# A hybrid diffusion trunk on one Trainium2 core: input projection and attention mixer A in one block instead of three

## The chip, the cores and the metric

The kernel runs on one core of one Trainium2 chip. The core has five engines that run side by side and wait for each other through semaphores: TensorE (PE in the profile; its weight loads are PEld), VectorE (DVE), ScalarE (ACT), GpSimd (POOL) and SyncE (SP), which issues nearly all the DMAs. The metric is device time of one launch in microseconds (us); lower is better.

## What is computed

Two transformer-like layers (`DEPTH` = 2) over 128 prompt tokens and 1024 latent tokens of width 1024. Only the mixing half of a layer matters here. One input projection `h @ w_in` gives the columns of three head groups: A is grouped-query attention (6 query heads, 2 key heads, head size 64), B an mLSTM, C a neighbourhood attention. Their outputs are joined and go through one output projection; a squared-ReLU MLP follows. Cut to what bears on the change:

```
qa, ka, va, qb, kb, vb, ob, gb, qc, kc, vc = split_projection(h @ w_in)
qa = axial_rope(rms_norm(split_heads(qa, H_ATTN), q_norm), row, col)   # prompt: no rope
ka = axial_rope(rms_norm(split_heads(ka, KV_ATTN), k_norm), row, col)
s = einsum('bqngd,bsnd->bngqs', q_block, k) * HEAD_DIM ** -0.5         # mixer A, 128 queries a block
o = einsum('bngqs,bsnd->bqngd', softmax(s), v)
```

Prompt queries read the 128 prompt keys; latent queries read 1024 latent keys and 128 cached ones in one softmax.

## The kernel before

Tokens lie in nine tiles of 128 (eight latent tiles and the prompt's). A precise product of two fp32 operands is made of rounded parts: every operand is split into a high part (fp32r, by ACT) and a low part (the rest, by DVE or POOL), and three matmuls give high*high, high*low and low*high. The same split is made of queries and keys.

A layer runs in sections: `project`, `mixer_a`, `mixer_c`, `mixer_b`, `tail`. Each section ends in `close_section`, a barrier of all engines that also clears the semaphores (line 173 in the profile). Inside a section there are `nc.Block`s; each engine's program for a block is written out in order, and at a block's end the engines meet again.

`project` goes over 20 weight pieces of 128 columns; each piece has three jobs of 384 tokens, and a job is 24 matmuls of 128x384 (L1218, L1219, L1220) into one PSUM bank (`bank`, four in turn). With nine gate jobs that is 69 jobs, numbered by `q`. Pieces of mixer C come last: values, keys, queries of head pair 0, then of pair 1, then of pair 2. The last two pieces are therefore pair 2's keys and queries, jobs 63 to 68. ACT copies a job out of PSUM into the strip buffers (`evict`, L1354) and DVE makes the low part (`lower`, L1604); SP stores the strips to DRAM. The tokens-by-columns form of A's queries lies ready in `mix[:, t, 0:384]` well before that, its keys are turned (transposed) and split in jobs 46, 49, 52 and 55 (`AT_KEYS`).

After the barrier `mixer_a` begins with a block of its own that turns the queries: for each of the nine tiles three 128x128 transposes on TensorE (L1644), two ACT instructions for the high part (L647, from `high_parts`) and two DVE instructions for the low part (L656, from `low_parts`). POOL clears the unused halves of the low keys (L669) there. SP waits in that block for the last stores.

A second block is the attention itself (`attention`). A unit is one 128-query block of one head; 54 units go two by two in 27 rounds, first three rounds of the prompt (128 keys), then 24 rounds of latents (1152 keys). In round p, TensorE turns the probabilities of the round's two units (`turn`, L733), makes the scores of the next two (`scores`, L725 and L726) and multiplies the probabilities with the values (`apply`, L746, with one transpose of the spread reciprocals, L749). DVE copies turned probabilities out of PSUM (`copy_groups`, L767), spreads the reciprocals of the sums (`spread_rden`, L808 and L811), takes the maxima of the next scores (`maximum`, L803) and writes the scaled output (`output`, L815). ACT does its share of the copies (L767), takes the turned reciprocals (L786) and the exponentials (`exp`, L779). During this block SP loads mixer C's operands for pair 0 and POOL adds the mask to its bias tables (`mask_tables`, L404).

Of the kernel before, what the change touches and what calls it, by code (L numbers as in the profile page):

```python
# [25 lines left out]
P = 128  # L26
# [3 lines left out]
LAT = 8  # L30
# [118 lines left out]
def build(nc, I, O):  # L149
    sems = {}  # L150
    with ExitStack() as ctx:
# [206 lines left out]
        for l in range(DEPTH):  # L358
# [14 lines left out]
            def load_c(sp, pair, loaded, tables_loaded):  # L373

                q, kh, kl, v, tables = c_sets[pair]
                for j in range(2):
                    sp.dma_start(tables[:, j, :], I["bias_tables"][l, 2 * pair + j]).then_inc(tables_loaded, 16)
                sp.dma_start(q[:, :, :].bitcast(F32), c_q_dram[pair].rearrange("j p t -> p j t")).then_inc(loaded, 16)
# [293 lines left out]
            def attention(tag, units, own, n_keys):  # L672
# [7 lines left out]
                spread = sb(f"{tag}_rden_spread", [P, 2, 2, HD], own)  # L680
                rden_T = sb(f"{tag}_rdenT", [P, 2, P], own)
# [3 lines left out]

# [16 lines left out]
                def S(i, a, b):  # L702
                    return psf[:, i % 2 * 1536 + a:i % 2 * 1536 + b]
# [6 lines left out]
                def out_p(p):  # L710
                    return ps[:, 6 + p % 2, 0:P]

                def rden_p(p):
                    return ps[:, 6 + p % 2, P:2 * P]

                def tensor(pe):
                    def scores(i):
                        if i >= 2:
# [33 lines left out]
                    scores(1)  # L752
                    for p in range(nu // 2):
                        turn(2 * p)
                        turn(2 * p + 1)
                        for i in (2 * p + 2, 2 * p + 3):
                            if i < nu:
                                scores(i)
                        apply(p)
# [10 lines left out]
                def scalar(act):  # L770
# [18 lines left out]
                    for p in range(nu // 2):  # L789
# [4 lines left out]
                        for i in (2 * p + 2, 2 * p + 3):  # L794
                            if i < nu:
                                exp(i)
                    take_rden(nu // 2 - 1)

                def vector(dve):
# [18 lines left out]
                    for p in range(nu // 2):  # L818
# [174 lines left out]
            def project():  # L993
# [8 lines left out]
                jobs += [("piece", p, n) for p in range(NA, len(pieces)) for n in range(3)]  # L1002
                first_job = [jobs.index(("piece", p, 0)) for p in range(len(pieces))]
                GATES_DONE = 3 * NA + NT
# [22 lines left out]
                KEY_TILES = ((0, 1, 2), (3, 4, 5), (6, 7, 8), (CTX_SLOT,))  # L1027

                with ExitStack() as own:
# [62 lines left out]

                    def bank(q, n):
# [1435 lines left out]
```

## Time and profile before

| | |
|---|---|
| runs of the kernel | 3374.52, 3378.96, 3379.73 us (median 3378.96) |
| span of the profiled execution | 3376.9 us (the page gives no other time of this execution) |
| PE busy | 3169.3 us, 94% of the span |
| DVE, ACT, POOL busy | 1312.3, 1529.8, 1496.4 us |
| layer 0, first prompt score to first latent score of mixer A | 402.86 to 410.74 us |
| layer 1, the same | 2070.16 to 2078.05 us |

The page's busy shares are means over stages with different limits. For a change in one place the views by stretch say more: the timeline gives, row by row, when an instruction began, how long it took and, in brackets, how long its engine had been idle before it and who ended that; the windows give busy time of each engine in a stretch and the clock that TensorE was granted (1.00 is 2.4 GHz, 0.50 is 1.2 GHz).

### The profile page before, as it was taken

What the parts mean: (1) busy time and instruction counts of PE and PEld (TensorE: products, weight loads), DVE (VectorE), ACT (ScalarE), POOL (GpSimd) and SP (SyncE); (2) the same over time, 40 slices, a digit from 0 to 9 for tenths busy, and PEclk for the clock granted to TensorE, in tenths of its full rate; (3) what the DMA queues carried; (4) which work ended last, traced back from release to release, by engine and by line L of the source; (5) the groups of instructions that cost most, each with busy time, mean ns of one, the idle gap of its engine ahead of it and who ended that gap; (6) DMA issues with size and microseconds to landing.
All of it is one profiled execution on the core that took longest, in us unless ns stands there. A gap on an engine that the chain in (4) does not pass through costs nothing. (4 is left out here: it accounts for less than half of the span.)

```text
span 3376.9 us, 50224 instructions
## 1 busy us (share of the span) xinstructions
PE 3169.3 (94%) x19554; PEld 2841.5 (84%) x19554; DVE 1312.3 (39%) x2230; ACT 1529.8 (45%) x3048; POOL 1496.4 (44%) x848
## 2 busy tenths in 40 slices
PE   4999899998899999999979998999799999999998
PEld 2999798876799989989969997987678999999997
DVE  3064377755621141141122434777655113113112
ACT  4223365554644454454442234655556444444443
POOL 1352101136755565565543421012476556556554
PEclk6999899998999999999989998999899999999999
DMA  5224501684534444444431344036554444445443
GB/s 191 74 73 107 155 2 59 200 282 146 167 120 127 142 137 125 144 132 128 146 104 41 92 115 127 2 94 215 183 157 152 128 141 146 125 126 159 134 126 112
DMA packets 359691, 433.36 MB, mean 128 GB/s; under 512 B 35512, under 2 KB 291272, under 8 KB 358944
## 3 DMA queue, kind: packets, MB, share of 16 engines
q1 hardware_dynamic: 359312, 430.01, 41.2%
q8 instruction: 157, 2.57, 0.3%
q14 instruction: 78, 0.64, 0.1%
q10 hardware_dynamic: 144, 0.13, 0.0%
HBM read 375.50 MB, written 54.58 MB: 127 GB/s over the span
## 5 line engine op out<-in xcount | busy, mean ns | idle before, releaser
L2363 POOL TENSOR_TENSOR w_lo<-w_raw,w_hi 128x1024 fp32r<-128x1024 f32 x432 | 1055.7, 2444 | 724.9 <-ACT w_hi L2283 724.9
L2283 ACT CAST w_hi<-w_raw 128x1024 fp32r<-128x1024 f32 x432 | 453.2, 1049 | 926.4 <-PE ps L2233 548.5
L2393 DVE TENSOR_TENSOR u_lo<-mix,u_hi 128x384 fp32r<-128x384 f32 x192 | 265.1, 1381 | 1208.4 <-ACT u_hi L2294 1208.4
L2231 PE MATMUL ps<-h_hi,w_hi 128*128 128x384 f32 x1536 | 519.8, 338 | 2.5 <-ACT mix L2290 2.5
L2233 PE MATMUL ps<-h_hi,w_lo 128*128 128x384 f32 x1536 | 519.1, 338 | 0.0
L2232 PE MATMUL ps<-h_lo,w_hi 128*128 128x384 f32 x1536 | 518.3, 337 | 0.0
L2248 PE MATMUL ps<-w_hi,u_hi 128*128 128x512 f32 x1152 | 456.1, 396 | 0.0
L2250 PE MATMUL ps<-w_hi,u_lo 128*128 128x512 f32 x1152 | 455.5, 395 | 0.0
L2249 PE MATMUL ps<-w_lo,u_hi 128*128 128x512 f32 x1152 | 454.6, 395 | 0.0
L1218 PE MATMUL ps<-h_hi,p_w_hi 128*128 128x384 f32 x960 | 331.4, 345 | 21.7 <-POOL p_w_lo L1432 21.7
L1220 PE MATMUL ps<-h_hi,p_w_lo 128*128 128x384 f32 x960 | 324.7, 338 | 0.0
L1219 PE MATMUL ps<-h_lo,p_w_hi 128*128 128x384 f32 x960 | 324.7, 338 | 0.0
L2231 PEld LDWEIGHTS ps<-h_hi,w_hi 128*128 128x128 f32 x1536 | 290.0, 189 | 11.0 <-issue 2.9
L2232 PEld LDWEIGHTS ps<-h_lo,w_hi 128*128 128x128 f32 x1536 | 290.0, 189 | 8.3
L2233 PEld LDWEIGHTS ps<-h_hi,w_lo 128*128 128x128 f32 x1536 | 289.9, 189 | 0.0
L2250 PEld LDWEIGHTS ps<-w_hi,u_lo 128*128 128x128 f32 x1152 | 216.3, 188 | 52.1
L2249 PEld LDWEIGHTS ps<-w_lo,u_hi 128*128 128x128 f32 x1152 | 216.6, 188 | 43.5
L2248 PEld LDWEIGHTS ps<-w_hi,u_hi 128*128 128x128 f32 x1152 | 216.7, 188 | 43.3
L1432 POOL TENSOR_TENSOR p_w_lo<-w_raw,p_w_hi 128x1024 fp32r<-128x1024 f32 x40 | 95.8, 2397 | 351.6 <-ACT p_w_hi L1327 351.6
L1218 PEld LDWEIGHTS ps<-h_hi,p_w_hi 128*128 128x128 f32 x960 | 182.2, 190 | 22.9 <-POOL p_w_lo L1432 22.5
L1219 PEld LDWEIGHTS ps<-h_lo,p_w_hi 128*128 128x128 f32 x960 | 182.3, 190 | 0.0
L1220 PEld LDWEIGHTS ps<-h_hi,p_w_lo 128*128 128x128 f32 x960 | 181.9, 189 | 0.0
(270 smaller groups left out, 5122.7 us busy)
## 6 DMA issues: line engine op xcount, KB each, us to landing
w_raw<-in_w_ffn_up SPq DMA_DIRECT2D x192, 512.0 KB, 4.1
w_raw<-in_w_ffn_down SPq DMA_DIRECT2D x192, 512.0 KB, 3.3
ring<-in_w_ada SPq DMA_DIRECT2D x80, 512.0 KB, 5.5
w_raw<-in_w_in SPq DMA_DIRECT2D x34, 512.0 KB, 4.1
out_y_sample<-x SPq DMA_DIRECT2D x32, 512.0 KB, 2.9
w_raw<-in_w_out SPq DMA_DIRECT2D x30, 512.0 KB, 3.3
x<-out_y_sample SPq DMA_DIRECT2D x24, 512.0 KB, 4.6
w_raw<-in_w_out SPq DMA_DIRECT2D x36, 256.0 KB, 4.1
```

The source lines that it names most:

```text
L1218: pe.matmul(bank(q, CW), wh[:, k, :], hi[:, k, cc], start=(k == 0), stop=False)
L1219: pe.matmul(bank(q, CW), wh[:, k, :], lo(n)[:, k, :], start=False, stop=False)
L1220: mm = pe.matmul(bank(q, CW), wl[:, k, :], hi[:, k, cc], start=False, stop=(k == KD - 1))
L2231: pe.matmul(ps[:, 6, 0:CW], wh[:, k, :], hi[:, k, cc], start=(k == 0), stop=False)
L2232: pe.matmul(ps[:, 6, 0:CW], wh[:, k, :], lo(n)[:, k, :], start=False, stop=False)
L2233: mm = pe.matmul(ps[:, 6, 0:CW], wl[:, k, :], hi[:, k, cc], start=False, stop=(k == KD - 1))
L2248: pe.matmul(ps[:, b, :], a, w_hi[:, s % 3, cc], start=first, stop=False)
L2249: pe.matmul(ps[:, b, :], a, w_lo[:, s % 3, cc], start=False, stop=False)
L2250: mm = pe.matmul(ps[:, b, :], a_lo, w_hi[:, s % 3, cc], start=False, stop=end)
L2283: act.copy(w_hi[:, i % 3, :], raw[:, i % 3, :]).then_inc(sem("piece_hi"), 1)
L2363: pool.tensor_tensor(w_lo[:, i % 3, :], raw[:, i % 3, :], w_hi[:, i % 3, :].bitcast(F32), ALU.subtract).then_inc(sem("piece_lo"), 1)
L2393: dve.tensor_tensor(u_lo[:, j % 2, m, :], square[:, i % 2, :], u_hi[:, j % 2, m, :].bitcast(F32), ALU.subtract).then_inc(sem("m_u_lo"), 1)
```

## The change

`project` and `mixer_a` become one function, `project_and_attend`, with one section and one block; the barrier between them and the first block of `mixer_a` are gone. What that block did is spread out:

- The last six jobs of the projection are reordered, so that the first third of the low part of `h` (`h_lo01`, its slot 0) is free earlier: keys n = 0 and 1, queries n = 0 and 1, then keys n = 2 and queries n = 2. Query tiles 1 to 4 are kept in that freed place (`a_q_ring`), the other five in `a_q_own`.
- Five query tiles are turned inside the projection, at jobs 57, 66, 66, 67 and 68 (`AT_QUERIES`), each behind that job's matmuls on TensorE, its eviction on ACT and its low part on DVE. The other four are turned in the prompt's rounds 0 and 1 of the attention, two a round: on TensorE between the next scores and `apply`, on ACT behind the exponentials, on DVE behind the maxima.
- Before the first turn of probabilities TensorE waits for all evictions and low parts of the projection; before unit 6, the first latent one, it waits for the low parts of all nine query tiles.
- POOL clears the low keys right after its last weight piece, and the low keys of mixer C after the first scores.
- SP stores the output gate six pieces into mixer C's nine instead of at the end. The last stores go on while the attention runs. Mixer C's operands are loaded after the first scores and its tables, which lie over `a_q_ring`, after unit 29's scores; so POOL's mask additions also come after that.
- In the attention the prompt's scores use PSUM banks 1 and 5, and the two reciprocal buffers lie at a fixed place.

```diff
+                jobs += [("piece", p, n) for p, n in ((KEY_PIECE, 0), (KEY_PIECE, 1), (QUERY_PIECE, 0), (QUERY_PIECE, 1), (KEY_PIECE, 2), (QUERY_PIECE, 2))]
+                AT_QUERIES = (57, len(jobs) - 3, len(jobs) - 3, len(jobs) - 2, len(jobs) - 1)
+                    q_ring = rounded_at(f"a_q_ring_{l}", [P, 4, 2, 3, P], ring_at)
+                    q_own = rounded_at(f"a_q_own_{l}", [P, 5, 2, 3, P], stack_at + 4 * A_KEEPS)
...
                 def tensor(pe):
+                    def turn_queries(i):
+                        if i >= n_turned + 2:
+                            pe.wait_ge(sem("a_q_low"), i - 1)
+                        for m in range(3):
+                            mm = pe.transpose(q_turned(i)[:, m, :], mix[:, i - 1, m * P:(m + 1) * P], ident[:, :])
+                        mm.then_inc(sem("a_q_turned"), 1)
...
+                        if i % 6 == 0:
+                            pe.wait_ge(sem("a_q_low"), NT if i else 1)
...
                     scores(0)
                     scores(1)
+                    pe.wait_ge(sem("p_evicted"), counts["jobs"])
+                    pe.wait_ge(sem("p_lowered"), counts["split"])
+                    pe.wait_ge(sem("p_turned_copied"), counts["turns"])
...
                         for i in (2 * p + 2, 2 * p + 3):
                             if i < nu:
                                 scores(i)
+                        for i in turned_in(p):
+                            turn_queries(i)
...
                                 exp(i)
+                        for i in turned_in(p):
+                            act.wait_ge(sem("a_q_turned"), i + 1)
+                            high_parts(act, q_turned(i), q=queries(i)).then_inc(sem("a_q_high"), 1)
...
                                 maximum(i)
+                        for i in turned_in(p):
+                            dve.wait_ge(sem("a_q_high"), i + 1)
+                            low_parts(dve, q_turned(i), q=queries(i)).then_inc(sem("a_q_low"), 1)
+                        if p == 1:
+                            dve.wait_ge(sem("p_og_stored"), 16)
...
+                            sp.wait_ge(sem("attn_a_scores_ready"), 1)
+                            sp.dma_start(outside, I["outside"]).then_inc(sem("c_tables_loaded"), 16)
+                            load_c_operands(sp, 0, sem("c_loaded"))
+                            sp.wait_ge(sem("attn_a_scores_ready"), 6 * 5)
+                            load_c_tables(sp, 0, sem("c_tables_loaded"))
...
+                                for i, at in enumerate(AT_QUERIES):
+                                    if at == q:
+                                        turn_queries(i)
+                            pe.wait_ge(sem("a_low_cleared"), 1)
+                            attend_tensor(pe)
...
-            project()
-            close_section()
-            open_section()
-            mixer_a()
+            project_and_attend()
```

On TensorE, at the join of projection and attention in layer 0, the kernel before has the last projection matmul (L1220), three branches between blocks, all 27 query transposes (L1644) and the first scores:

```order
L1219 MATMUL ps<-h_lo_1,p_w_hi 128x384
L1220 MATMUL ps<-h_hi,p_w_lo 128x384
L1117 UNCONDITIONAL_BRANCH
L1638 UNCONDITIONAL_BRANCH
L1644 MATMUL ps<-ident_sb,mix 128x128 x27
L1633 UNCONDITIONAL_BRANCH
L1677 UNCONDITIONAL_BRANCH
L725 MATMUL ps<-a_kT_high,a_qT 128x128
L726 MATMUL ps<-a_kT_low,a_qT 128x128
```

The changed kernel has there (its lines are other ones: L1303 is the same projection matmul, L1332 the turn of the prompt's keys of mixer C, L1386 a query tile, L753 and L754 the scores):

```order
L1301 MATMUL ps<-h_hi,p_w_hi 128x384
L1302 MATMUL ps<-h_lo_1,p_w_hi 128x384
L1303 MATMUL ps<-h_hi,p_w_lo 128x384
L1332 MATMUL ps<-ident_sb,p_work 128x128
L1386 MATMUL ps<-ident_sb,mix 128x128 x3
L753 MATMUL ps<-a_kT_high,a_q_own_664 128x128
L754 MATMUL ps<-a_kT_low,a_q_own_664 128x128
```

The branches are gone, three of the 27 transposes stand here, and the other 24 have moved: 12 to jobs 57, 66 and 67 and 12 into the first two rounds.

On VectorE, from there to the prompt's second round, before: the last low part of the projection (L1604), the low parts of all queries, then maxima, a copy, the reciprocal and its spread, and the next maxima:

```order
L1604 TENSOR_TENSOR p_strips_660<-ps,p_strips_660 128x128
L1117 UNCONDITIONAL_BRANCH
L1658 UNCONDITIONAL_BRANCH
L656 SCALAR_TENSOR_TENSOR a_qT<-ps,a_qT 64x3x128 x18
L1633 UNCONDITIONAL_BRANCH
L1679 UNCONDITIONAL_BRANCH
L803 TENSOR_REDUCE small<-ps 128x1 x2
L767 COPY hT<-ps 128x128
L808 RECIPROCAL small<-small 128x2
L811 COPY attn_a_rden_spread<-small 128x128
```

And of the change, from the maxima of round 1 on (L841 maximum, L663 low part of queries, L853 output, L802 copy, L846 and L849 the reciprocal and its spread), ahead of which the same four low parts stand in round 0:

```order
L663 SCALAR_TENSOR_TENSOR a_q_own_664<-ps,a_q_own_664 64x384 x4
L802 COPY hT<-ps 128x128
L846 RECIPROCAL small<-small 128x2
L849 COPY attn_a_work_665<-small 128x128
L841 TENSOR_REDUCE small<-ps 128x1 x2
L663 SCALAR_TENSOR_TENSOR a_q_own_664<-ps,a_q_own_664 64x384 x4
L853 TENSOR_TENSOR mix<-ps,attn_a_work_665 128x128
L802 COPY hT<-ps 128x128
```

Four low parts (two tiles) now stand between a round's maxima and the copy with which the next round begins, twice.

## Rows read from the trace of the kernel before

**Rows 1.** The page's first line.
```profile
span 3376.9 us, 50224 instructions
```

**Rows 2.** Timeline, layer 0's join: start us, us, engine, line, operation, [idle before <-releaser].
```profile
383.66 0.34 PE L1220 MATMUL ps<-h_hi,p_w_lo 128*128 128x384 f32 x1
384.03 0.54 ACT L1354 CAST p_strips<-ps 128x256 fp32r<-128x256 f32 x2 [3.68 <-PE ps L1220]
384.61 0.62 DVE L1604 TENSOR_TENSOR p_strips<-ps,p_strips 128x256 fp32r<-128x256 f32 x2 [3.67 <-ACT p_strips L1354]
...
390.24 2.79 PE L1644 MATMUL ps<-ident_sb,mix 128*128 128x128 f32 x12 [6.24 <-PEq L173]
391.15 9.03 ACT L647 ACTIVATE a_qT<-ps 64x384 fp32r<-64x384 f32 x18 [6.58 <-PE ps L1644]
392.16 10.37 DVE L656 SCALAR_TENSOR_TENSOR a_qT<-ps,a_qT 64x384 fp32r<-64x384 f32 x18 [6.94 <-ACT a_qT L647]
...
402.86 0.45 PE L725 MATMUL ps<-a_kT_high,a_qT 128*128 128x128 f32 x1 [3.98 <-PEq L1633]
```

**Rows 3.** Timeline, layer 0's prompt rounds, up to the first latent scores.
```profile
403.55 0.72 DVE L803 TENSOR_REDUCE small<-ps 128x1 f32<-128x128 f32 x2 [1.02 <-PE ps L726]
404.39 0.90 PE L733 MATMUL ps<-ident_sb,hT 128*128 128x128 f32 x2 [0.45 <-ACT hT L779]
...
407.00 0.19 ACT L779 ACTIVATION_READ_ACCUMULATOR hT<-ps,small 128x1 f32 x1
...
407.65 0.29 DVE L767 COPY hT<-ps 128x128 f32<-128x128 f32 x1 [0.95 <-PE ps L733]
...
409.74 0.19 ACT L779 ACTIVATION_READ_ACCUMULATOR hT<-ps,small 128x1 f32 x1
...
410.40 0.29 DVE L767 COPY hT<-ps 128x128 f32<-128x128 f32 x1 [0.76 <-PE ps L733]
...
410.74 0.80 PE L725 MATMUL ps<-a_kT_high,a_qT 128*128 128x512 f32 x1 [0.17 <-DVE hT L767]
```

**Rows 4.** Timeline, layer 1's join: TensorE's last projection matmul and first latent scores.
```profile
2050.20 0.34 PE L1220 MATMUL ps<-h_hi,p_w_lo 128*128 128x384 f32 x1
...
2078.05 0.80 PE L725 MATMUL ps<-a_kT_high,a_qT 128*128 128x512 f32 x1 [0.17 <-DVE hT L767]
```

**Rows 5.** Timeline, a latent round, from one turn to the next.
```profile
443.49 2.13 PE L733 MATMUL ps<-ident_sb,hT 128*128 128x128 f32 x18
...
446.75 2.62 DVE L803 TENSOR_REDUCE small<-ps 128x1 f32<-128x1152 f32 x2 [0.54 <-PE ps L726]
...
450.07 2.13 PE L733 MATMUL ps<-ident_sb,hT 128*128 128x128 f32 x18
```

**Rows 6.** Windows: PE, PEld, DVE, ACT, POOL busy (x), PEclk, DMA share, GB/s.
```profile
387.00:388.00 1.00, 0.00 (x0) 0.00 (x0) 0.00 (x0) 0.00 (x0) 0.00 (x0) 0.96 1.04 212
...
415.00:416.00 1.00, 0.90 (x7) 0.42 (x6) 0.69 (x1) 1.00 (x2) 1.00 (x1) 0.88 1.16 333
...
726.00:730.00 4.00, 1.50 (x8) 1.18 (x7) 1.14 (x3) 2.82 (x16) 2.37 (x4) 0.91 0.16 67
```

**Rows 7.** Timeline, mixer B in layer 0: a pause of TensorE.
```profile
728.88 0.50 PE L1817 MATMUL ps<-causal_sb,ident_rounded 128*128 128x512 f32 x1 [2.50 <-ACT b_exponents L1889]
```

**Rows 8.** Timeline, layer 0: POOL's mask additions and the DVE copy behind them.
```profile
410.52 5.77 POOL L404 TENSOR_TENSOR ring<-ring,rows_at_lo 128x1280 f32<-128x1280 f32 x2 [15.52 <-DMA ring<-in_bias_tables]
...
410.79 2.73 DVE L811 COPY attn_a_rden_spread<-small 128x128 f32<-128x128 f32 x1
...
419.64 0.23 DVE L811 COPY attn_a_rden_spread<-small 128x128 f32<-128x128 f32 x1
```

**Rows 9.** Timeline and windows, layer 0: pair 2's values stored, its first queries evicted.
```profile
363.60 0.33 SPq L1143 DMA_DIRECT2D c_v_rows<-p_work  x1
...
366.00:368.00 2.00, 2.00 (x14) 2.00 (x13) 0.22 (x1) 0.48 (x1) 0.00 (x0) 1.00 0.08 20
...
375.59 0.48 ACT L1354 CAST p_strips<-ps 128x384 fp32r<-128x384 f32 x1 [3.45 <-PE ps L1220]
```

More of the change, by code:

```diff
@@ L669, in clear_low, with attention @@
                     pool_step(pool.memset(k_low[half(1 - j), j].bitcast(F32), 0.0))
-            def attention(tag, units, own, n_keys):
+            def attention(tag, units, queries, n_turned, at, n_keys, counts):
                 nu = len(units)
@@ L679, in attention @@
                 PT = hflat[:, 2 * n_keys:6 * n_keys].rearrange("p (a n) -> p a n", a=4)
[L680 to L681 removed]
+                work = plain_at(f"{tag}_work_{l}", 4 * P, at)
+                spread = work[:, 0:2 * P].rearrange("p (a j d) -> p a j d", a=2, j=2)
+                rden_T = work[:, 2 * P:4 * P].rearrange("p (a n) -> p a n", a=2)
                 nmax = small[:, 64:68]
@@ L1027, in project @@
                 KEY_TILES = ((0, 1, 2), (3, 4, 5), (6, 7, 8), (CTX_SLOT,))
+                TILES = [PROMPT] + list(range(LAT))
                 with ExitStack() as own:
@@ L1091, in project, with queries @@
                     FORWARD, BACKWARD = slice(0, 64), slice(64, P)
+                    q_ring = rounded_at(f"a_q_ring_{l}", [P, 4, 2, 3, P], ring_at)
+                    q_own = rounded_at(f"a_q_own_{l}", [P, 5, 2, 3, P], stack_at + 4 * A_KEEPS)
+                    after_queries = stack_at + 4 * (A_KEEPS + 5 * 6 * P)
+                    def queries(i):
+                        return q_ring[:, i - 1] if 1 <= i <= 4 else q_own[:, max(0, i - 4)]
+                    units = []
+                    for i, t in enumerate(TILES):
+                        for g_, n in ((g_, n) for g_ in range(3) for n in range(2)):
+                            if t == PROMPT:
+                                segments, vs, nk = [(t * P, (t + 1) * P, 0)], [t], P
+                            else:
+                                segments = [(0, 512, 0), (512, 1024, 512), (CTX_SLOT * P, (CTX_SLOT + 1) * P, 1024)]
+                                vs, nk = list(range(LAT)) + [CTX_SLOT], 9 * P
+                            q, keys = unit_operands(queries(i)[:, :, g_, :], a_KH, a_KL, n, segments)
+                            units.append({"q": q, "keys": keys, "n": nk, "v": [a_V[:, x, half(n)] for x in vs], "tile": i,
+                                          "out": mix_turned[:, g_, t * P:(t + 1) * P]})
+                    counts = {"jobs": len(jobs), "split": len(split_jobs), "turns": len(turns),
+                            "bank1": max(q for q in range(len(jobs)) if q % 4 == 1)}
+                    counts["bank1_split"] = sum(1 for q in split_jobs if q <= counts["bank1"])
+                    attend_tensor, attend_scalar, attend_vector = attention("attn_a", units, queries, len(AT_QUERIES), after_queries, 9 * P, counts)
                     def bank(q, n):
@@ L1693, in mixer_c @@
+                                for i, at in enumerate(AT_QUERIES):
+                                    if at == q:
+                                        dve.wait_ge(sem("a_q_high"), i + 1)
+                                        low_parts(dve, ps[:, 6 + i % 2, 0:384].rearrange("p (m n) -> p m n", m=3), q=queries(i)).then_inc(sem("a_q_low"), 1)
+                            attend_vector(dve)
             def mixer_c():
```

137 lines of the change are left out of this document (66 added, 71 removed).

## The prediction

> **What bounds the kernel now.** TensorE does: 94% of the span. So I looked for where it does not run at full pace around the change, and read the timeline at the join of projection and attention. In layer 0 the last projection matmul ends at 383.66 + 0.34 = 384.00 [rows 2]; I call this T. Then TensorE idles 6.24 us through the barrier, the query block lasts from 390.24 to the first prompt scores at 402.86, and the prompt's rounds last until the first latent scores at 410.74 [rows 2, 3]. T to first latent scores is therefore 26.74 us. In layer 1, T is 2050.20 + 0.34 = 2050.54 and the first latent scores come at 2078.05 [rows 4]: 27.51 us. What comes after that is steady: a latent round runs from 443.49 to 450.07, 6.58 us [rows 5], with TensorE nearly without a pause and DVE idle 0.54 us before its maxima. There are 24 such rounds a layer, and the change leaves their instructions alone. The question is thus how long T to the first latent scores takes in the changed kernel.
>
> **The new way from T to the first latent scores, step by step.** I add up durations of rows along the chain that ends last.
> Behind T stand, for ACT, the last eviction, which starts 0.03 after T and takes 0.54 [rows 2], to 0.57; then the copy of the prompt's turned keys, which is as large as the 128x128 copies of 0.29 [rows 3], to 0.87; then the high part of query tile 4, two of the 18 instructions that took 9.03, 0.50 each [rows 2], to 1.87. DVE finished the last low part (0.62) by 1.23 and then waits for the high part; its own part is two of the 18 that took 10.37, 0.58 each [rows 2]: to 3.0. Only then comes the first maximum. From the first maximum to the first turn of probabilities it is 404.39 - 403.55 = 0.84 [rows 3]: the first turn is at T + 3.9. TensorE's own work in this time (the turn of keys, three transposes, four score matmuls) is below 1 us and waits for none of it; its wait for all evictions and low parts ends at 1.23, before the exponential does.
> Round 0: the last exponential of the next pair ended, with its accumulator read, at 407.00 + 0.19 = 407.19, 2.80 after the first turn [rows 3]. Behind it ACT now makes high parts, 1.0 for the first tile, and DVE, a tile behind, low parts for two tiles, 4 x 0.58 = 2.3. DVE's copy that opens round 1 stands behind these, and TensorE's scores of unit 4 wait for this copy. So it starts 2.8 + 1.0 + 2.3 = 6.1 after the first turn, where before it was 407.65 - 404.39 = 3.26 [rows 3].
> Round 1: from that copy to the end of its last exponential it was 409.74 + 0.19 - 407.65 = 2.28 [rows 3]; then again 1.0 and 2.3, and the output that stands behind the low parts on DVE, about 0.3 (taken as the 128x128 copy of 0.29 [rows 3]). The copy that opens round 2 starts 5.9 after the former, against 2.75 before. From it to the first latent scores it is 410.74 - 410.40 = 0.34 [rows 3]; the wait for all nine low parts ends earlier than that copy.
> Sum: 3.9 + 6.1 + 5.9 + 0.3 = 16.2 us. TensorE's transposes in these rounds (12, two tiles a round) run while ACT and DVE hold the chain, and cost nothing there.
> These rows were taken at half clock. That is the right end for the changed kernel: TensorE idles here for nearly 3 us after its first scores, and a pause of 2.50 us in mixer B was enough for the clock to fall, the mean over 726 to 730 being 0.91 [rows 6, 7]. In the kernel before it fell in the window 387 to 388, about 4 us after T (0.96) [rows 6]. At full clock the 0.9 us of turns and scores in each round halve: 15.3. I take 16.2 and keep 15.3 as the lower end.
>
> **What moves in front of T.** Four tiles, 12 transposes, now stand in the stream of the projection on TensorE. Eighteen transposes in a row take 2.13 [rows 5], so 0.118 each: 1.4 us a layer, all of it on the path. Their high and low parts, at most 2.0 on ACT and 2.3 on DVE behind job 66, lie beside the next job, which takes 4.2 us (the evictions of two jobs apart began at 375.59 and 384.03 [rows 2, 9]), and are paid nowhere; if they ran over, the next tile's turn would wait for them on TensorE. The reordered last jobs are the same matmuls. They let the first queries' eviction come one job earlier, at about 371.4 instead of 375.59; it waits for the store of pair 2's values, issued at 363.60 and over before 368 (DMA share 0.08 in the window 366 to 368) [rows 9], so this costs nothing and has some 3 us to spare. The other stores run on behind the attention, which needs none of them; before, the barrier waited for them.
> So T to the first latent scores counts 16.2 + 1.4 = 17.6 us. Layer 0 gains 26.74 - 17.6 = 9.1, layer 1 27.51 - 17.6 = 9.9: together 19.0 us.
>
> **What moves behind it.** From the first latent scores on both kernels start at half clock; before, the clock rose in the window 415 to 416 (0.88) [rows 6], 4 to 5 us after them, and I take the same for the change: 0. POOL's mask additions move. They took 5.77 us for two, and a DVE copy of 0.23 that began beside the first took 2.73, till this addition was done [rows 8]. In the kernel before that fell into the slow start; now it falls among full rounds, at an unknown phase. A round has one such copy every 6.58 us, so it meets an addition in 5.77/6.58 = 88% of cases and then waits anything up to 5.77/2 = 2.89, of which 0.54 is idle time of DVE anyway [rows 5]. Upper end 2.35 a layer, lower end 0; the mean, 0.96 x 0.88 = 0.85 a layer, is what I take: 1.7 us lost.
> The Trainium skill, SBUF — State Buffer, section "Who interferes with whom", says that a DVE instruction in a two-port mode and a GpSimd instruction lock each other out for the whole instruction. The 2.73 us copy agrees with it; with the rule this term stays, without it the sum below would come out 1.7 us lower.
> Net gain: 19.0 - 1.7 = 17.3 us. Against the profiled span, 3376.9 [rows 1], this gives 3359.6. The page has no other time for that execution; the span lies inside the runs of 3374.52 to 3379.73. Taking the difference from their median, 3378.96 - 17.3 = **3361.7 us**.
>
> **Rivals.**
> *The clock holds.* If the few matmuls of the rounds keep TensorE at 2.4 GHz, the rounds take 15.3 instead of 16.2, and the first latent scores, which ran at half rate for 4.3 us, save up to 2.1 more: 3.0 a layer, 6 in all, 3355.7 us. For it: the clock lasted about 4 us after T, longer than the first pause here. Against it: the 2.50 us pause that sufficed, and three pauses in a row.
> *POOL costs more.* The mask additions at their upper end, 4.7 us instead of 1.7, and POOL's clearing of mixer C's low keys, which now runs beside the prompt's rounds and can hold the same copy there by about 1 us a layer: 3367 us. For it: the copy stands exactly between the copies of a round and its maxima.
> *The gain is lost in the rounds.* The freed time is no gain if the prompt's rounds swell by as much: T to the first latent scores would have to be above 23 us in each layer, 6 us more than my sum. Every serial step I found is in it; a hop between engines costs under 0.1 us in these rows. Some 3375 us.
> *Slower.* Mixer A's latent rounds become longer: reciprocals, queries and PSUM places have moved, and DVE has only 0.54 us of slack a round [rows 5]. With 48 rounds, 17.3/48 = 0.36 us a round eats the gain, and 0.6 a round would give 3378.96 - 17.3 + 28.8 = 3390 us. Against it: the instructions of a round, their sizes and order are the same, and TensorE sets its length.
>
> **How the numbers follow.** Forecast 65%, clock holds 15%, POOL costs more 12%, gain lost 5%, slower 3%. The first three are faster by far more than 0.2% (6.8 us), which is about what a measurement of this kernel can tell from no change: faster 0.92, same 0.05, slower 0.03. The range covers the first three cases with some 3 us of scatter as between the runs: 3353 to 3368.
>
> **What would show it.** In the profile after: no barrier (line 173) between the last projection matmul and the first scores; some 16 us from there to the first 128x512 scores in both layers (15 if the clock was at 1.00 throughout); in the prompt's rounds, DVE's four low parts in a row just ahead of the copy; a window of TensorE's clock at 0.50 before the first latent scores; latent rounds of 6.58 us, but for one or two a layer beside POOL's additions. The prediction is wrong if that stretch takes over 20 us, if the clock holds, or if later rounds are longer.

## The result and the profile after

The changed kernel takes 3357.35 us (median; 3356.8 to 3359.16) against 3379.35 us for the kernel before on the same chip: 0.9938 of it, 95% interval 0.9926 to 0.995. That is 22.0 us less by the medians and 21.1 us by the profiled spans:

```profile
span 3355.8 us, 50172 instructions
...
PE 3160.8 (94%) x19554; PEld 2837.4 (85%) x19554; DVE 1310.9 (39%) x2230; ACT 1528.0 (46%) x3048; POOL 1496.0 (45%) x848
```

TensorE's busy time fell by 8.5 us (before: 3169.3), its idle time by 12.6; the busy time of the other engines is within 0.15% of before. The timeline of layer 0 shows the join that [rows 2, 3] show of before (L1303 last projection matmul, L1386 query tile 4, L753 scores, L654 and L663 high and low parts, L841 maxima, L814 exponentials, L761 turns of probabilities, L736 query tiles 5 to 8, L802 copies):

```profile
383.62 0.34 PE L1303 MATMUL ps<-h_hi,p_w_lo 128*128 128x384 f32 x1
...
383.90 0.49 PE L1386 MATMUL ps<-ident_sb,mix 128*128 128x128 f32 x3
384.15 0.31 PE L753 MATMUL ps<-a_kT_high,a_q_own 128*128 128x128 f32 x1
...
384.58 0.99 ACT L654 ACTIVATE a_q_ring<-ps 64x384 fp32r<-64x384 f32 x2
...
385.60 1.13 DVE L663 SCALAR_TENSOR_TENSOR a_q_ring<-ps,a_q_ring 64x384 fp32r<-64x384 f32 x2 [0.42 <-ACT a_q_ring L654]
...
386.76 0.49 DVE L841 TENSOR_REDUCE small<-ps 128x1 f32<-128x128 f32 x2
387.09 0.37 ACT L814 ACTIVATE hT<-ps,small 128x128 f32<-128x128 f32 x1 [1.52 <-DVE small L841]
...
387.69 0.59 PE L761 MATMUL ps<-ident_sb,hT 128*128 128x128 f32 x2 [2.90 <-ACT hT L814]
...
389.78 0.20 ACT L814 ACTIVATION_READ_ACCUMULATOR hT<-ps,small 128x1 f32 x1
389.88 1.98 ACT L654 ACTIVATE a_q_own<-ps 64x384 fp32r<-64x384 f32 x4
...
390.88 2.28 DVE L663 SCALAR_TENSOR_TENSOR a_q_own<-ps,a_q_own 64x384 fp32r<-64x384 f32 x4 [1.47 <-ACT a_q_own L654]
...
393.19 0.29 DVE L802 COPY hT<-ps 128x128 f32<-128x128 f32 x1
...
396.38 2.28 DVE L663 SCALAR_TENSOR_TENSOR a_q_own<-ps,a_q_own 64x384 fp32r<-64x384 f32 x4 [1.39 <-ACT a_q_own L654]
...
398.90 0.28 DVE L802 COPY hT<-ps 128x128 f32<-128x128 f32 x1
...
399.23 0.80 PE L753 MATMUL ps<-a_kT_high,a_q_ring 128*128 128x512 f32 x1 [1.82 <-DVE hT L802]
```

T, the end of the last projection matmul, is 383.62 + 0.34 = 383.96. The first prompt scores start 0.19 us later instead of 18.9, the first latent scores at T + 15.27 instead of T + 26.74. In layer 1 T is 2038.78 + 0.34 = 2039.12 and the first latent scores come at 2054.39, T + 15.27 again, instead of 27.51. In both prompt rounds VectorE's copy stands behind four low parts (2.28 us; in the second round with the output, 0.29, between them), and TensorE waits for it (1.82 in the second). The clock fell behind the first pause, and rose again behind the first latent scores (windows; the columns are those of [rows 6]):

```profile
387.00:388.00 1.00, 0.31 (x2) 0.19 (x2) 0.25 (x2) 0.81 (x4) 0.01 (x1) 1.00 1.05 263
388.00:389.00 1.00, 0.90 (x6) 0.71 (x7) 0.83 (x4) 0.27 (x1) 0.00 (x0) 0.96 0.98 203
389.00:390.00 1.00, 1.00 (x7) 1.00 (x6) 0.41 (x2) 0.82 (x5) 0.00 (x0) 0.50 0.91 186
...
402.00:403.00 1.00, 1.00 (x5) 0.81 (x4) 1.00 (x1) 0.00 (x0) 0.00 (x0) 0.71 0.97 393
```

A latent round is as long as before ([rows 5], 6.58 us): from 444.69 to 451.27.

### The profile page after: what moved, and what is told of

It is laid out like the page before. It is cut to its first block and busy times, and to the rows that moved or that the text cites. A ratio compares the mean times of both kernels' runs of the same rounds, so it can differ in the third digit from the quotient of the medians.

```text
span 3355.8 us, 50172 instructions
## 1 busy us (share of the span) xinstructions
PE 3160.8 (94%) x19554; PEld 2837.4 (85%) x19554; DVE 1310.9 (39%) x2230; ACT 1528.0 (46%) x3048; POOL 1496.0 (45%) x848
## 5 line engine op out<-in xcount | busy, mean ns | idle before, releaser
L1303 PE MATMUL ps<-h_hi,p_w_lo 128*128 128x384 f32 x960 | 324.2, 338 | 0.0
L1303 PEld LDWEIGHTS ps<-h_hi,p_w_lo 128*128 128x128 f32 x960 | 181.6, 189 | 0.0
```

Of the source, the lines that this page charges most:

```text
L1303: mm = pe.matmul(bank(q, CW), wl[:, k, :], hi[:, k, cc], start=False, stop=(k == KD - 1))
```

## The experiments

All are edits of the changed kernel (e11 is that kernel itself), timed beside the kernel before; e9 and e10 were run only once, for their traces. This table puts together what their traces show from T on (us, layer 0 / layer 1); the text below names its rows.

| kernel | first prompt scores | first latent scores |
|---|---|---|
| before | 18.9 / 19.6 | 26.7 / 27.5 |
| the change, old job order, stores waited for (e10) | 8.24 / 8.23 | 21.89 / 21.88 |
| the change, old job order (e7) | 0.41 / 0.41 | 16.10 / 16.60 |
| the change | 0.19 / 0.19 | 15.27 / 15.27 |
| the change, stores waited for (e3) | 12.53 / 12.56 | 26.17 / 25.87 |
| tiles 1 to 4 all behind the last job (e4) | 4.53 / 4.53 | 20.10 / 20.10 |
| late tiles spread (e2) | 0.19 / 0.19 | 12.11 / 12.17 |

### Waiting for the stores again (e3)

```diff
                             pe.wait_ge(sem("a_low_cleared"), 1)
+                            pe.wait_ge(late_stores, 64 * (l + 1))
                             attend_tensor(pe)
```

> The changed kernel, but TensorE waits for the last stores of the projection (mixer C's last queries) before the prompt's first scores, so that the overlap of stores and attention is undone and the new places of the query tiles stay. Theory A: the last stores are issued until 392.9 us in the changed kernel's trace, and land after that; the first scores then come at about T + 9.5 instead of T + 0.2, and since the last query tile is made ready meanwhile, the first maximum moves by 7 us: 7 to 8 us a layer, 15 us in all, 3372 us. So two thirds of the gain of 22 us come from no longer waiting for stores and the meeting of the engines, one third from where the queries are turned. Theory B: the overlap with the stores is worth little since the prompt's rounds are slow anyway, and most of the gain comes from turning the queries elsewhere: below 3364 us.

Measured: 3382.69 us, 1.0008 of before (0.9999 to 1.0017). The whole gain is gone, not two thirds of it. The timeline shows why the expectation was too low: the last store is issued until 392.10 + 1.31 = 393.41, but TensorE goes on at 396.97, 3.6 us later, when it has landed (T is 384.44 in this trace). The time of landing was left out of the 9.5 us.

```profile
392.10 1.31 SPq L404 DMA_DIRECT2D c_q_columns<-p_strips  x1
...
396.97 0.44 PE L753 MATMUL ps<-a_kT_high,a_q_own 128*128 128x128 f32 x1 [12.09 <-issue]
```

### The order of the last jobs, without and with the wait (e7, e10)

```diff
-                jobs += [("piece", p, n) for p in range(NA, len(pieces) - 2) for n in range(3)]
+                jobs += [("piece", p, n) for p in range(NA, len(pieces)) for n in range(3)]
...
-                jobs += [("piece", p, n) for p, n in ((KEY_PIECE, 0), (KEY_PIECE, 1), (QUERY_PIECE, 0), (QUERY_PIECE, 1), (KEY_PIECE, 2), (QUERY_PIECE, 2))]
...
-                AT_QUERIES = (57, len(jobs) - 3, len(jobs) - 3, len(jobs) - 2, len(jobs) - 1)
+                AT_QUERIES = (57, len(jobs) - 2, len(jobs) - 2, len(jobs) - 1, len(jobs) - 1)
```

e10 has the wait of e3 as well.

> The changed kernel with the projection's last six jobs in the order of the kernel before (keys 0, 1, 2, then queries 0, 1, 2). The place of the first four tiles is then free one job later, so tiles 1 and 2 are turned behind the job before the last, tiles 3 and 4 behind the last. Theory A: the stores' order does not matter since nothing waits for them, and the only price is a second tile behind the last job, one tile's low part on VectorE, 1.14 us: first latent scores at T + 16.4 instead of 15.3, 2.3 us in all, 3360 us. Theory B: the old order also brings the stores of the keys out of the way earlier (the last store was issued at 391.7 in the changed kernel), and something behind the stores (the loads of mixer C) comes earlier, which makes good for it: 3357 us or below.

> The changed kernel with the last six projection jobs in the old order and TensorE waiting for the last stores of mixer C's queries before the prompt's first scores, so that what is left of the change is only that the queries are turned in other places. Theory A: in the new order the keys' stores are issued behind the last job and push the queries' stores back (last issue at 391.7 in the changed kernel, 387.2 before), so with the wait the first scores came at T + 12.5; in the old order they should come at T + 6 to 7, as TensorE started at T + 6.2 in the kernel before, and the first latent scores at T + 19.5 to 20.5. Theory B: the stores take as long in either order, and the first scores come at T + 10 or later.

Measured: e7 3361.38 us, 0.9945 (0.9932 to 0.9957), the first latent scores at T + 16.1 and 16.6, so theory A: a second tile behind the last job costs VectorE's low part, and the reordering is worth 0.8 to 1.3 us a layer. e10, one run, took 3373.84 us (span 3372.1; the kernel before beside it 3377.8); its T is 383.25. With the wait the old order is the better one: the first scores come at T + 8.24 instead of 12.53, since the last store is issued until T + 4.60 (387.85) instead of T + 8.97. That is later than the expected 6 to 7 (and the first latent scores come at 21.9 instead of 19.5 to 20.5) because the landing again takes 3.6 us, from 387.85 to 391.49:

```profile
386.46 1.39 SPq L404 DMA_DIRECT2D c_q_columns<-p_strips  x1
...
391.49 0.45 PE L753 MATMUL ps<-a_kT_high,a_q_own 128*128 128x128 f32 x1 [7.58 <-issue]
```

In the kernel before the last of these stores was issued at the same point, until 387.21 + 1.39 = 388.60, T + 4.60, and TensorE started at T + 6.24 [rows 2], before a store needing 3.6 us could have landed: its barrier stood behind the issue of the stores, not behind their landing. For the landing SP waited another 2.0 us after the barrier (waits of SP, L1633), while the queries were already being turned.

```profile
387.21 1.39 SPq L397 DMA_DIRECT2D c_q_columns<-p_strips  x1
```

So the gain splits, by the table: turning the queries in other places without the barrier, but behind the landing of the stores, 4.9 and 5.6 us a layer (before to e10); running on beside the stores another 5.8 and 5.3 (e10 to e7); the reordering 0.8 and 1.3 (e7 to the change); the transposes in front of T are not in these numbers. With the reordered jobs alone the wait for the stores would have eaten everything (e3).

### All tiles behind the last job (e4)

```diff
-                AT_QUERIES = (57, len(jobs) - 3, len(jobs) - 3, len(jobs) - 2, len(jobs) - 1)
+                AT_QUERIES = (57, len(jobs) - 1, len(jobs) - 1, len(jobs) - 1, len(jobs) - 1)
```

> The changed kernel with query tiles 1, 2 and 3 turned behind the last projection job, with tile 4, instead of behind the jobs before it. Theory A, the prediction's two terms: beside jobs 67 and 68 the high and low parts cost nothing, and the nine transposes cost 0.11 us each on TensorE's path. Behind the last job each tile costs VectorE's 1.14 us in a row: the first maximum moves from T + 2.8 to T + 6.2, T itself comes 1.0 us earlier: 2.4 us more a layer, some 5 us in all, 3362 us. Theory B: the parts beside the last jobs are not free (the last evictions and low parts come late because of them), so that moving them behind costs less than 1 us a layer: 3357 to 3359 us.

Measured: 3367.65 us, 0.9962 (0.9949 to 0.9975); theory A, but more than it counted. The first latent scores moved by 4.83 us, not 3.4, while in layer 1 the projection was 1.0 us shorter, as expected: 3.8 us a layer, 7.7 in all. The median is 10 us above the change's; what is left of that lies in the scatter of these runs (3358.8 to 3368.54). The traced run is the fastest of them, 3358.8, so in it other stages made up for most of the 7.7 us. The timeline shows the rest: tiles are turned into two PSUM places in turn, so the transposes of tile 3 wait for tile 1's low part (2.06 us); so ScalarE's and VectorE's parts of tile 3 start late (VectorE idles 0.91 us), and TensorE's clock was already at 0.50 in the window 386 to 387.

```profile
384.24 2.28 DVE L663 SCALAR_TENSOR_TENSOR a_q_ring<-ps,a_q_ring 64x384 fp32r<-64x384 f32 x4 [0.41 <-ACT a_q_ring L654]
385.42 0.90 PE L1386 MATMUL ps<-ident_sb,mix 128*128 128x128 f32 x3 [2.06 <-DVE a_q_ring L663]
386.42 0.98 ACT L654 ACTIVATE a_q_ring<-ps 64x384 fp32r<-64x384 f32 x2 [1.21 <-PE ps L1386]
...
387.43 2.28 DVE L663 SCALAR_TENSOR_TENSOR a_q_ring<-ps,a_q_ring 64x384 fp32r<-64x384 f32 x4 [0.91 <-ACT a_q_ring L654]
```

In the changed kernel the same parts lie beside the next job, and the eviction that follows still waits for TensorE, not for them (ACT, timeline):

```profile
375.04 1.99 ACT L654 ACTIVATE a_q_ring<-ps 64x384 fp32r<-64x384 f32 x4
379.48 0.54 ACT L1451 CAST p_strips<-ps 128x256 fp32r<-128x256 f32 x2 [2.45 <-PE ps L1303]
```

### Three times the transposes in the projection (e5)

```diff
-                                for m in range(3):
+                                for m in [0, 1, 2] * (3 if i < 4 else 1):
```

> The changed kernel with the transposes of query tiles 0 to 3 made three times over inside the projection (24 transposes more a layer, same results). Theory A, the prediction's term: a transpose in the projection's stream costs TensorE 0.11 to 0.12 us and lies wholly on the path, so the last projection matmul ends 2.7 us later in each layer: 5 to 6 us in all, 3363 us. Theory B: TensorE waits for evictions between these jobs anyway and the transposes fall into that idle time: the last projection matmul moves by less than 1 us a layer, 3357 to 3359 us.

Measured: 3363.71 us, 0.9959 (0.9946 to 0.9973); theory A. The last eviction starts at 2045.45 instead of 2039.15 in layer 1. Of these 6.30 us 3.66 were there before the first of the added transposes (an earlier eviction starts at 1939.80 instead of 1936.14), so the 24 transposes cost 2.64 us, 0.110 each (2.63 in layer 0). Nothing hides them.

```profile
2039.15 0.54 ACT L1451 CAST p_strips<-ps 128x256 fp32r<-128x256 f32 x2 [2.93 <-PE ps L1303]
```
```profile
2045.45 0.54 ACT L1451 CAST p_strips<-ps 128x256 fp32r<-128x256 f32 x2 [3.13 <-PE ps L1303]
```

The first row is the changed kernel's, the second e5's.

### POOL's additions: more of them, and at another phase (e1, e9)

```diff
+                            for _ in range(8):
+                                for j in range(2):
+                                    pool_step(pool.tensor_tensor(c_sets[0][4][:, j, :], c_sets[0][4][:, j, :], outside, ALU.add))
                             mask_tables(pool, 0, sem("c_tables_ready"))
```
```diff
-                            sp.wait_ge(sem("attn_a_scores_ready"), 6 * 5)
+                            sp.wait_ge(sem("attn_a_scores_ready"), 6 * 5 + 1)
```

The first is e1, the second e9.

> The changed kernel, with POOL's two mask additions of mixer A's latent rounds preceded by 16 more of the same size in each layer (the masked places get the same large negative number again, which the softmax does not see). In the changed kernel's trace the two additions, 2.92 us each, met no VectorE copy that took over 0.32 us. Theory A, the prediction's price: a VectorE copy of the reciprocals that begins beside an addition waits till it is done, so each pair of additions costs a round 0.85 us on average, up to 2.35. Eight more pairs cover some 47 us, 7 rounds: 6 to 7 us more a layer, 12 to 14 us in all, about 3370 us, with several of these copies at 1 to 3 us instead of 0.23. Theory B, the additions cost nothing among the latent rounds because the copy that was slow in the kernel before was slow for another reason, or the wait falls in idle time: within 2 us of 3357, copies at 0.23 throughout.

> The changed kernel, with mixer C's tables loaded after unit 30's scores instead of unit 29's. That is 5.4 us later in the round's frame of 6.59 us (units 28 and 29 are scored in one round, 1.14 us apart), so POOL's two additions start 1.1 us earlier against the round's copies. Theory A: in the changed kernel the pair (481.06 to 486.86) fitted by its phase between two copies of the reciprocals (480.1 and 486.7) and cost under 0.3 us; the phase is set by the wait and the transfer's time, not by chance. Now the first addition should begin at about 486.5 and the copy at 486.7 wait for its end: one copy of 2.7 to 2.9 us in each layer, and the stretch from the first to the last latent score 156.1 to 156.4 us instead of 154.7. Theory B: the pair costs nothing at other phases either, or the phase is chance: copies at 0.23 to 0.3 us, 154.6 to 154.9.

Measured: e1 3370.21 us, 0.998 (0.9972 to 0.9989), theory A. From the first to the last latent score it takes 160.16 and 159.90 us instead of 154.70 and 154.85: 5.3 us a layer for eight pairs, 0.66 a pair. VectorE's copies of the reciprocals (L849, 0.23 us) show it; three of layer 0's seven beside the additions took 2.76 to 2.88 (two of them here), and a round with one is 1.4 to 1.5 us longer (492.21 to 500.19, from the first L802 row to the second, is 7.98 instead of 6.58):

```profile
492.21 1.02 DVE L802 COPY hT<-ps 128x384 f32<-128x384 f32 x2 [1.02 <-PE ps L761]
...
494.19 2.76 DVE L849 COPY attn_a_work<-small 128x128 f32<-128x128 f32 x1
...
500.19 1.02 DVE L802 COPY hT<-ps 128x384 f32<-128x384 f32 x2 [0.52 <-PE ps L761]
...
502.45 0.46 DVE L849 COPY attn_a_work<-small 128x128 f32<-128x128 f32 x1
...
509.03 2.88 DVE L849 COPY attn_a_work<-small 128x128 f32<-128x128 f32 x1
```

The wait ends with one addition, not with the row of them: the copies of 0.46 got in between two. In the changed kernel the pair lies between two copies, and none took over 0.32 us in this trace (0.60 in that of e11):

```profile
481.06 5.80 POOL L411 TENSOR_TENSOR ring<-ring,rows_at_lo 128x1280 f32<-128x1280 f32 x2 [94.06 <-DMA ring<-in_bias_tables]
```

e9, one run (3363.84 us), hit in one layer and missed in the other. In layer 0 the copy began 0.16 us behind the addition and was held; in layer 1 it began 0.06 us ahead of it and was not. The stretch of latent scores took 156.82 in layer 0 and 154.81 in layer 1. In layer 1 of the kernel before, too, the copy began ahead of the addition, by 0.14 us, and was not held (the last two rows).

```profile
489.04 5.79 POOL L411 TENSOR_TENSOR ring<-ring,rows_at_lo 128x1280 f32<-128x1280 f32 x2 [100.39 <-DMA ring<-in_bias_tables]
...
489.20 2.86 DVE L849 COPY attn_a_work<-small 128x128 f32<-128x128 f32 x1
...
2148.36 0.23 DVE L849 COPY attn_a_work<-small 128x128 f32<-128x128 f32 x1
...
2148.42 5.82 POOL L411 TENSOR_TENSOR ring<-ring,rows_at_lo 128x1280 f32<-128x1280 f32 x2 [99.92 <-DMA ring<-in_bias_tables]
```
```profile
2078.10 0.23 DVE L811 COPY attn_a_rden_spread<-small 128x128 f32<-128x128 f32 x1
...
2078.24 5.78 POOL L404 TENSOR_TENSOR ring<-ring,rows_at_lo 128x1280 f32<-128x1280 f32 x2 [15.91 <-DMA ring<-in_bias_tables]
```

So the wait is real, and the phase decides what it costs. The wait that starts the transfer sets that phase, but not to a tenth of a microsecond: the additions came at T + 97.1 and 97.4 in the change and at T + 103.4 and 103.0 here, 6.3 and 5.6 us later where 5.4 was expected. Of the first, 0.5 us is that the latent scores of this layer began at T + 15.74 instead of 15.27; counted from them, the additions began at 87.70 and 87.69. The kept traces with the load behind unit 29's scores (the change and the edits other than e1 and e9, 22 layers) bear the phase out: the additions began 81.6 to 83.1 us after the first latent scores, and the copy beside them took 0.23 to 0.82 us in 19 layers and 1.12, 1.35 and 1.75 in the other three, never 2.7 or more.

### The late tiles spread over the rounds (e2, e12)

The edit turns tile 5 behind the first scores and tile 6 and 7 ahead of the scores of rounds 0 and 1; tile 8 stays behind those of round 1. ScalarE makes tile 5's, 6's and 7's high parts ahead of its exponentials; VectorE makes each low part behind the maxima of the same round, tile 5's behind the first maxima.

```diff
-                    return [i for i in (n_turned + 2 * p, n_turned + 2 * p + 1) if i < NT]
+                    return {-1: [n_turned], 0: [n_turned + 1], 1: [n_turned + 2]}.get(p, [])
+                def turned_behind(p):
+                    return {1: [n_turned + 3]}.get(p, [])
...
+                        for i in turned_in(p):
+                            queries_high(i)
                         for i in (2 * p + 2, 2 * p + 3):
                             if i < nu:
                                 exp(i)
+                        for i in turned_behind(p):
+                            queries_high(i)
...
```

> The changed kernel with the four late query tiles spread differently: tile 5 is turned right after the prompt's first scores, its high part made ahead of the first exponential and its low part behind the first maxima; tile 6 in round 0 and tile 7 in round 1 ahead of the scores and the exponentials; tile 8 in round 1 behind the exponentials, as now. Theory A: the prompt's rounds are set by the chain ScalarE high part (0.99 us a tile), then VectorE low part (1.14 a tile), which stand one behind the other with nothing beside them; where a high part lies in ScalarE's idle time ahead of an exponential (1.5 us before the first), it is free. I then count first turn at T + 3.7, copy of round 1 at T + 7.0 instead of 9.2, copy of round 2 at T + 11.6, first latent scores at T + 12.0 instead of 15.3: 3 us a layer less, about 3351 us. Theory B: these rounds wait for something else (TensorE at half clock, or hops between engines): the first latent scores stay at T + 15, 3357 us.

> The changed kernel once more, to stand beside the spread version on one chip. Both theories: 3357 us within 2, first latent scores at T + 15.3 in both layers.

> The version with the four late query tiles spread, once more, beside the changed kernel on the same chip. Theory A: the 3.1 us a layer that its trace shows from the last projection matmul to the first latent scores (T + 12.1 instead of 15.3) reach the end: 5 to 6 us below the changed kernel, 3351 to 3352 us. Theory B: they are given back in the stages behind mixer A, where the granted clock fell in other places from run to run: within 2 us of the changed kernel.

Measured: e2 3352.43 us, 0.9924 (0.9911 to 0.9936); on one chip e12 3353.38 us, 0.9928 (0.9915 to 0.994), and the changed kernel (e11) 3358.73 us, 0.9942 (0.9927 to 0.9956). By the medians the spread version is 5.3 us faster than the change, though these two intervals overlap. The traces show where it comes from: the first latent scores at T + 12.1 in both layers of both runs, 3.1 us earlier than the change, as counted (12.0). The high part that cost 1 us in the chain now ends ahead of the first exponential (ACT idle 0.51 us there, 1.52 in the change), and the low part lies where VectorE waited for turns:

```profile
386.59 0.98 ACT L654 ACTIVATE a_q_own<-ps 64x384 fp32r<-64x384 f32 x2
...
388.08 0.37 ACT L821 ACTIVATE hT<-ps,small 128x128 f32<-128x128 f32 x1 [0.51 <-DVE small L854]
388.27 1.12 DVE L663 SCALAR_TENSOR_TENSOR a_q_own<-ps,a_q_own 64x384 fp32r<-64x384 f32 x2
```

### TensorE kept at work in its pauses (e6, e8)

```diff
+                    def spin(bank, n):
+                        for _ in range(n):
+                            pe.transpose(ps[:, bank, 0:P], ident[:, :], ident[:, :])
                     scores(0)
                     scores(1)
+                    pe.wait_ge(sem("a_q_low"), 4)
+                    spin(7, 20)
...
                         turn(2 * p + 1)
+                        spin(5, {1: 12, 2: 12}.get(p, 0))
```

e6 is this on the changed kernel, e8 on the spread version (18 transposes first, then 12 in round 2).

> The changed kernel with TensorE kept at work in its pauses: 20 transposes of the identity into an unused PSUM place behind the prompt's first scores, 12 behind the turns of rounds 1 and 2 (they compute nothing that is used). Theory A, the rival of the prediction that the clock holds: with the pauses filled the granted clock stays at 1.00 from the last projection matmul on. Rounds 1 and 2, whose turns and scores ran at half clock, become some 1 us shorter, and the first latent scores, which stood at half clock for 3.4 us, save up to 1.7: 2 to 2.7 us a layer, about 3352 us. Theory B: the clock falls even so, and then the added transposes take twice the time and hold up the scores: 0 to 3 us more a layer, 3357 to 3363 us.

> The version with the four late tiles spread (tile 5 ahead of the first exponential, 6 in round 0, 7 and 8 in round 1; first latent scores at T + 12.1), with 18 transposes of the identity behind tile 5's and 12 behind the turns of round 2 (they compute nothing that is used). Theory A: the clock holds at 1.00, and round 1, the 0.6 us of turns and the latent scores run at full rate: 1.5 to 2.5 us a layer, about 3348.5 us. Theory B: the clock falls even so: 3352 to 3355 us.

Measured: e6 3363.39 us, 0.9952 (0.9938 to 0.9965); e8 3352.71 us, 0.9924 (0.9913 to 0.9936). The clock did hold through the prompt's rounds, in e8 into the latent ones too (windows, e6 and then e8):

```profile
386.00:390.00 4.00, 3.21 (x26) 2.66 (x24) 2.83 (x9) 1.47 (x8) 1.47 (x2) 1.00 0.99 226
390.00:394.00 4.00, 2.42 (x22) 1.85 (x20) 2.51 (x5) 2.76 (x10) 0.00 (x0) 1.00 0.92 197
394.00:398.00 4.00, 3.50 (x29) 2.92 (x29) 2.31 (x8) 3.06 (x10) 0.00 (x0) 1.00 0.89 237
398.00:402.00 4.00, 2.58 (x9) 2.15 (x10) 2.46 (x7) 0.00 (x1) 0.00 (x0) 0.78 0.96 339
...
566.00:570.00 4.00, 4.00 (x18) 3.23 (x18) 3.45 (x15) 1.47 (x5) 3.79 (x3) 0.50 0.97 392
```
```profile
398.00:402.00 4.00, 2.97 (x22) 2.34 (x21) 3.08 (x4) 2.21 (x3) 0.00 (x0) 1.00 0.96 348
...
562.00:566.00 4.00, 4.00 (x20) 3.23 (x20) 3.80 (x15) 1.60 (x6) 3.79 (x3) 0.57 0.97 375
```

But the first latent scores came only 0.33 us earlier than in the change (T + 14.94), and 0.45 earlier than in e2 (T + 11.66): these rounds wait for ScalarE and VectorE, so TensorE's rate counts for little there. In e8 the latent scores and rounds behind them saved about 1 us more a layer. At the end no gain can be told from the scatter: e8 has the same ratio to the kernel before as e2, and e6 is above the change, with intervals that overlap. In both, mixer C began at half clock in layer 0 (0.57 in the window 562 to 566 of e8, 0.50 in 566 to 570 of e6; 1.00 in both in the change). Whether the added work causes that is not settled: in e1, which adds nothing on TensorE, the clock was at 0.62 in 570 to 574.

## Why the prediction held, step by step

**The bound and the chain.** Right. TensorE's idle time at the join was what the change removed, and the chain that ends last was the predicted one: high part on ScalarE, low part on VectorE, first maximum, then two rounds in each of which VectorE's copy stands behind four low parts. e2 changes only where the four late tiles stand in that chain, and takes 3.1 us out of it.

**The sum behind T.** Counted 16.2 us, measured 15.27 in both layers. First turn T + 3.9, measured 387.69 - 383.96 = 3.7; round 0 6.1, measured 393.19 - 387.69 = 5.5; round 1 5.9, measured 398.90 - 393.19 = 5.7; the rest 0.3, measured 0.33. The mis-sized term is the first one of round 0: the last exponential ended 389.78 + 0.20 - 387.69 = 2.3 us after the first turn, not 2.8. The rows for that term were at half clock, while here the clock was still at 0.96 in the window 388 to 389. With some 0.2 in each of the other steps that is 1.9 us over both layers.

**In front of T.** Counted 1.4 us a layer for 12 transposes. e5 gives 0.110 us each, 1.3; and from the eviction ahead of the first of them to the last one it takes 84.37 us in the change (299.62 to 383.99) and 83.13 before (300.90 to 384.03), 1.24 more. That their high and low parts are paid nowhere is shown by the change's own ScalarE rows, idle 2.45 us ahead of the next eviction; e4 shows what they cost without that cover.

**The stores.** The step said that the other stores run on behind the attention and cost nothing, which is right, and that the barrier waited for them, which is half right: it waited until they were issued, not until they had landed, and SP's wait for the landing lay beside the turning of the queries. The prediction named no price for the case that the cover is gone. e3 gives it: 10.9 and 10.6 us a layer, nearly the whole gain, because with the reordered jobs the last store is issued until T + 8.97 instead of T + 4.60, and lands 3.6 us after that. The reordered jobs were taken as free; they are so only because nothing waits.

**The clock.** Right that it falls and that the latent scores start at half clock. The rival that it holds gave 15.3 us for the rounds. The rounds took 15.3 with the clock down from 389 on; e6 shows that a held clock is worth 0.3 us in them, not the 0.9 that the rival counted. So it is chance that the rival's 15.3, and with it its 3355.7 us, lies nearer to the measurement than the forecast's 16.2 and 3361.7. The term taken as 0 held: by the windows the clock rose 3.4 and 3.7 us after the first latent scores, before 4.5 and 2.9, in sum nearly the same.

**POOL's additions.** The mechanism was right, the size was off: counted 1.7 us lost, and in the trace no copy took over 0.32 us, against the one of 2.73 in [rows 8]. A hit made its round 1.4 to 1.5 us longer in e1 and e9 (the whole stretch 2.1 in e9), within the upper end of 2.35. What failed is the mean: the phase was treated as chance, with a hit in 88% of cases, where a wait on one unit's scores and a transfer set it to within 1.5 us, to a place in the round at which the copy waits little. The prediction did not know that place, so the 1.4 us are luck. From the first to the last latent score the change takes 154.70 and 154.85 us, before 155.12 and 154.12: 0.3 us lost in all. POOL's clearing of mixer C's low keys cost nothing either: it ended at 384.63 + 2.37 = 387.00, ahead of the first copy of the reciprocals at 388.55 (0.23 us). The rule that the prediction took from the Trainium skill, SBUF — State Buffer, section "Who interferes with whom", agrees with e1 and e9, also in that whoever issues first has the ports: a copy that begins 0.16 us behind an addition waits for its end, one that begins 0.06 us ahead of it does not.

**The whole.** Both layers gain 11.5 + 12.2 = 23.7 us from T to the first latent scores (forecast 10.5 + 11.3), lose 2 x 1.3 in front of T and 0.3 in the latent rounds: 20.8, against 21.1 by the spans. The forecast was 17.3; of the 3.5 missing, 1.9 are the rounds, 1.4 POOL's term, 0.2 the transposes. That the sum fits so well is partly luck: T in layer 0 was no later than before (383.96 against 384.00), since the stretch ahead of the moved transposes was 1.3 us shorter in this trace, and of the 22.9 us gained by the last latent score of layer 1 (2209.24 against 2232.17) 1.8 were lost again behind it. The medians differ by 22.0; such microseconds are within the scatter of the runs. None of the rivals happened: nothing was lost in the rounds, and the latent rounds are 6.58 us as before.

## What to carry to other kernels

At a join of two stages, write down which engine's work ends last once the barrier is gone, and count each instruction put on that engine; here the high and low parts of four tiles, on two engines far from their limit, made up 5 us of each layer (rounds 0 and 1 took 11.2 us instead of 6.0), and placing them in those engines' waits took 3 us back. A reordering that brings one operand early can push the stores late: ask whether anything still waits for their landing, and count landing apart from issue. A rare conflict between two engines is a matter of phase; find what sets the phase before taking a mean.

## What had not been expected of the hardware

- The last store landed 3.6 us after its issue ended (393.41 to 396.97, and 387.85 to 391.49), with the DMA engines busy for most of it (share 0.88 to 0.95 from 393 to 396 in e3); waiting for issue and waiting for landing differ by that much.
- VectorE's copy slipped in between two POOL additions that stood back to back (0.46 us in e1), so a long row of additions costs a round no more than one.
- With transposes of the identity in the pauses the granted clock stayed at 1.00 (2.4 GHz) through rounds in which it otherwise fell to 0.50 (1.2 GHz), and yet no gain of the whole kernel could be told from the scatter.
